# One megabyte of the last expert unit: sixteen transfers of eight partitions in place of one of 128

**Trace summary.** The page is one execution under the profiler, slowest core; times in us unless marked ns, Lnnn a source line. Parts: engine busy times, 40 slices in busy tenths (PEclk is TensorE's granted clock), DMA queues, the critical chain, the costliest instruction groups (busy, mean ns, idle before and its releaser), DMA issues.

```text
span 1468.1 us, 15803 instructions
## 1 busy us (share of the span) xinstructions
PE 1085.5 (74%) x6838; PEld 611.4 (42%) x6838; DVE 411.7 (28%) x766; ACT 338.7 (23%) x594; POOL 18.6 (1%) x38
## 2 busy tenths in 40 slices
PE   6999999999999999865566555565565666556655
PEld 3865788888989885311121111121111111111111
DVE  2657674656879863100000000000000000000001
ACT  2445563645654853000000000000000000000001
POOL 1200000000000000000000000000000000000000
PEclk9999999999999998977887887878887778788778
DMA  9989356553673588999999999999999999999996
GB/s 362 336 342 341 131 198 199 175 200 126 192 249 123 197 336 354 433 434 429 430 429 435 431 429 430 433 433 429 431 431 433 430 430 431 435 429 428 433 433 281
DMA packets 80639, 516.06 MB, mean 352 GB/s; under 512 B 6559, under 2 KB 46858, under 8 KB 63930
## 3 DMA queue, kind: packets, MB, share of 16 engines
q1 hardware_dynamic: 79024, 512.01, 85.8%
q0 software_dynamic: 1056, 2.43, 0.6%
q10 hardware_dynamic: 490, 0.61, 0.1%
HBM read 513.83 MB, written 1.07 MB: 351 GB/s over the span
## 4 chain that ended last, share of the span: by engine, by line
DMA 53%; PE 39%; DVE 6%; ACT 1%; issue 1%; SPq 0%; DVEq 0%; ACTq 0%
DMA expert_ring<-in_w_up_e 20%; DMA expert_ring<-in_w_gate_e 18%; DMA expert_ring<-in_w_down_e 15%; PE PS L613 6%; PE PS L614 6%; PE PS L615 6%; PE PS L1175 6%; PE PS L660 5%; PE PS L662 3%; PE PS L1212 2%; DVE wR L382 2%; PE PS L718 1%; PE PS L607 1%; DMA ring<-in_w_ada 1%; PE PS L687 1%
## 5 line engine op out<-in xcount | busy, mean ns | idle before, releaser
L1175 PE MATMUL PS<-expert_ring,xeT 128*32 128x512 f32 x2048 | 317.2, 777 | 227.0 <-DMA expert_ring<-in_w_up_e 124.0
L1175 PEld LDWEIGHTS PS<-expert_ring,xeT 128*32 128x32 f32 x2048 | 75.6, 137 | 464.8 <-issue 212.8
L1849 DVE TENSOR_TENSOR expert_rows<-expert_rows,PS 128x512 f32<-128x512 f32 x16 | 11.0, 687 | 807.9 <-PE PS L1175 807.9
L1212 PE MATMUL PS<-expert_ring,expert_rows 128*32 128x512 f32 x992 | 155.7, 779 | 99.4 <-DMA expert_ring<-in_w_down_e 97.1
L382 DVE TENSOR_TENSOR wR<-ring,wR 128x1024 fp32r<-128x1024 f32 x144 | 170.6, 1227 | 65.7 <-ACT wR L375 65.5
L375 ACT ACTIVATE wR<-ring 128x1024 fp32r<-128x1024 f32 x144 | 144.2, 1053 | 120.8 <-PE PS L615 120.7
L1212 PEld LDWEIGHTS PS<-expert_ring,expert_rows 128*32 128x32 f32 x992 | 38.9, 137 | 204.8 <-issue 115.2
L660 PE MATMUL PS<-hR,wR 128*128 128x512 f32 x320 | 112.6, 397 | 0.8 <-DVE wR L382 0.8
L662 PE MATMUL PS<-hR,wR 128*128 128x256 f32 x320 | 89.8, 281 | 0.0
L2209 ACT ACTIVATE selx<-PS 128x256 f32<-128x256 f32 x16 | 6.1, 383 | 329.5 <-PE PS L607 329.5
L613 PE MATMUL PS<-hR,wR 128*128 128x256 f32 x280 | 80.2, 287 | 0.8 <-DVE wR L382 0.8
(11 more groups left out here) (310 smaller groups left out, 1226.0 us busy)
## 6 DMA issues: line engine op xcount, KB each, us to landing
expert_ring<-in_w_down_e SPq DMA_DIRECT2D x30, 4096.0 KB, 44.3
expert_ring<-in_w_up_e SPq DMA_DIRECT2D x30, 4096.0 KB, 43.1
expert_ring<-in_w_gate_e SPq DMA_DIRECT2D x29, 4096.0 KB, 43.1
ring<-in_w SPq DMA_DIRECT2D x32, 1024.0 KB, 5.4
ring<-in_w_in SPq DMA_DIRECT2D x31, 1024.0 KB, 5.3
ring<-in_w_ada SPq DMA_DIRECT2D x24, 1024.0 KB, 10.2
expert_ring<-in_w_gate_e SPq DMA_DIRECT2D x5, 2048.0 KB, 12.2
ring<-in_w_out SPq DMA_DIRECT2D x8, 1024.0 KB, 11.0
```

What stands on the lines that cost most here:

```text
L1175: mm = nc.tensor.matmul(PS[32 * j:32 * j + 32, kind // 2, :], xeT[:, e // GROUP % 2, k, own], w[:, j // 2, j % 2, :, :], start=(k == 0), s ...
L1212: mm = nc.tensor.matmul(PS[32 * at:32 * at + 32, 3, :], hidT[:, c % 4, 2 * q + c // 4, :], w[c][:, 512 * half:512 * (half + 1)], start=(q ...
```

**Starting point.**

| | before |
|---|---|
| three runs, us | 1469.17, 1468.55, 1474.19 |
| profiled execution, us | 1469.92 |
| its span, us | 1468.1 |
| PE / PEld / DVE / ACT busy, share of the span | 74% / 42% / 28% / 23% |
| chain that ended last: DMA / PE / DVE / ACT | 53% / 39% / 6% / 1% |
| moved, mean over the span | 516.06 MB, 352 GB/s |
| SyncE's queue (q1): packets, MB, share of 16 engines | 79024, 512.01, 85.8% |
| ScalarE's queue (q10): packets, MB | 490, 0.61 |

**Task.**

```python
def expert_choice_ffn(h, w_router, w_gate, w_up, w_down):
    aff = jax.nn.softmax(jnp.einsum('bsd,de->bse', h, w_router).astype(jnp.float32), axis=-1)
    g, idx = lax.top_k(aff.transpose(0, 2, 1), cap)          # cap = 32 tokens of each expert
    xe = h[bidx, idx]
    hid = (jax.nn.silu(jnp.einsum('becd,edf->becf', xe, w_gate))
           * jnp.einsum('becd,edf->becf', xe, w_up))
    ye = jnp.einsum('becf,efd->becd', hid, w_down) * g[..., None].astype(h.dtype)
    return jnp.zeros_like(h).at[bidx, idx].add(ye)
...
    x = x + expert_choice_ffn(h2, w_router, w_gate, w_up, w_down)
    return rms_norm(x, norm_f_g)
```

**Modification.** Slices 4 and 5 of the last unit (1 MB, 8 KB of each of the 128 partitions) are loaded by sixteen transfers, each of eight partitions, in the place of one; all add to the same semaphore, and TensorE waits until it holds 256 instead of 16. The transfers of slices 6 and 7 come behind them, as before.

```diff
                     for sem, first, last in zip(tail_loaded, (4, 6, 7), (6, 7, 8)):
                         part = slice(first * D, last * D)
-                        sp.dma_start(expert_ring[:, FILL[b], part], src[:, part]).then_inc(sem, 16)
+                        if first > 4:
+                            sp.dma_start(expert_ring[:, FILL[b], part], src[:, part]).then_inc(sem, 16)
+                            continue
+                        for eight in range(P // 8):
+                            own = slice(8 * eight, 8 * eight + 8)
+                            sp.dma_start(expert_ring[own, FILL[b], part], src[own, part]).then_inc(sem, 16)
                     continue
@@
                             if c != 5:
-                                pe.wait_ge(tail_loaded[(c - 4) // 2 + c // 7], 16)
+                                pe.wait_ge(tail_loaded[(c - 4) // 2 + c // 7], 16 if c > 4 else 16 * (P // 8))
```

**After the run.** New time over old: 1.0069, so slower.

| | before | changed |
|---|---|---|
| median, us (lowest to highest of 6) | 1469.34 (1465.54 to 1474.19) | 1481.22 (1478.12 to 1483.39) |
| ratio, 95% interval | | 1.0069 (1.0051 to 1.0087) |
| profiled execution, us; its span, us | 1469.92; 1468.1 | 1478.12; 1476.3 |
| packets of SyncE's queue | 79024 | 79136 |

The changed kernel is slower, by 7.5 to 12.8 us (interval times 1469.34).

A forecast was written before the change was run, and what follows sets the result against it. The prediction took the DMA queue, ended by its slowest engine, as the bound. Shifts from 2.4 us forward to an end at 1471.6 us nearly cancelled, with a little for completions: 1469.6 us, range 1466.6 to 1472.2, 0.94 for within 0.5%.

The forecast's parts named there:

- the dearest case that was priced: Last unit's slices 4 and 5 on four engines: three shares more, 7.4 us, giving 1476.5 us.
- where the kernel is bound: At the kernel's end it waits for the DMA queue; the last transfer lands at 1457.86 us after 43.31 us queued.
- issue is not the limit: Sixteen more issues take about 11 us, out by 1426, some 25 us before the queue comes to them.
- how many engines take a transfer: ScalarE's 490 packets read as if each row of a small transfer went to one engine with its own completion.
- rows cut over all 16 engines: In slices 4 and 5, all engines share eight rows; only some completions are added, an estimated 0 to 1 us.
- the same eight engines with the slowest among them: Eight engines always take slices 4 and 5, carrying 2.45 us more; the end moves to about 1471.6 us.
- the same eight without it: The eight engines taking slices 4 and 5 are those idle by 1452; the end moves up to 2.4 us forward.
- a packet's time was taken as fixed: At the end, the slowest engine's share of 1 MB was priced at the earlier pace, about 2.45 us.

**Why the prediction was wrong.**

The forecast was 1469.6 us, no change; the kernel took 1481.22 us against 1469.34, a ratio of 1.0069 (1.0051 to 1.0087), and 1.0047 (1.0030 to 1.0064) when timed again. The 1481.22 us lie above even the dearest case that was priced, 1476.5 us for four engines.

**The main cause.** Several engines write to the same few partitions at the same time, eight engines to eight neighbours in each small transfer, and that slows the transfers down. In the changed kernel 0.91 of the 16 DMA engines were busy and moved 221 GB/s, where before the change 0.91 gave 373; the median 8 KB packet took 508 ns in place of 312. With the same sixteen transfers on eight engines, read from the same places, but each written to every fourth partition of the lower half (0 to 63), no 8 KB packet took over 400 ns, 0.87 of the engines moved 344 GB/s, and the ratio was 1.0009 (0.9987 to 1.0031). The end part, from TensorE's start on the second half of the last up unit to the end of the span, had grown by 6.4 us; 3.7 of these went with the neighbours, and 2.7 stayed.

**Right: where the kernel is bound, and that issue is not the limit.** The end hangs on the last unit's transfers, and sixteen issues took 5.35 us (11 had been reckoned), long before the queue came to them.

**Right: how many engines take a transfer.** From ScalarE's packets the prediction read that an eight-row transfer brings eight completions. SyncE's queue had 112 packets more, 16 x 8 in place of 16. From 1461 to 1464 us two engines (0.12 of 16) worked alone at 49 GB/s. The Trainium skill, "DMA: Bandwidth & Descriptors", section "Why a DMA increments its semaphore by 16 and not by 1", says that the largest number up to 16 that divides the outer dimensions of both sides gives the engines, and that the lowest-numbered ones are taken. By that rule all sixteen transfers lie on the same eight; the packet count agrees with eight for each. That they are the same eight shows in the trace of the kernel that writes to the lower half alone: put together by their times, its 128 packets of 8 KB lie in eight rows of sixteen, and the engine that ends last is one of these eight.

**Wrong in weight: the case that came true got too little.** The prediction let three cases nearly cancel: rows cut over all 16 engines, the same eight engines with the slowest among them, and the same eight without it. The packet count had already spoken against the first. The second came true, and its price was about right as far as it went: 2.45 us had been reckoned, and with the writes on every fourth partition of the lower half slices 4 and 5 came 2.35 us later than before the change (the end part 2.7 us longer, with the last slices' products at a granted clock of 0.50, 1.2 GHz).

**The step that failed: a packet's time was taken as fixed.** Each engine's share was priced at the pace of before, 64 KB in 2.45 us, whoever else writes beside it. That put the larger term at nothing: 3.7 of the 6.4 us, with 96 of the 128 packets of 8 KB over 400 ns where before one was. Three more runs show that it is the place written, not the number or the reads, and not the uneven load alone:

- Eight transfers of sixteen neighbours, with all 16 engines loaded alike, still took 1.0041 (1.0025 to 1.0058) of the time before, at 209 GB/s with 0.98 busy. The uneven load is not needed.
- With the eight rows read from every fourth row of HBM and written to neighbours, nothing was gained: 1.0058 (1.0027 to 1.0089).
- Sixteen thin transfers of all 128 partitions, as many and as large, took 1.0015 (0.9998 to 1.0033).

**The loss reaches transfers that were not changed.** The 2 MB ahead of the changed megabyte, issued earlier, arrived 4.2 us later. The engines do not keep step: before the change they ran out of work over some 7 us, from 0.91 busy at 1450 to 0.05 at 1457. So the first of them begin on the small transfers while the last are still on the 2 MB, and these pay too: 53 of their 128 packets of 16 KB took over 800 ns, where before the change none took over 624. With the writes kept apart, the 2 MB came at 14.63 us behind the last up unit, against 14.59 before the change.

**How near is too near.** With the eight rows on every fourth partition of both halves, the first 47 packets of 8 KB, written to partitions 0 to 63, took 309 to 316 ns. Those from 1453 to 1456, by their order the ones to 64 to 127, took 609 to 636 ns, twice as long, and the 16 KB packets beside them doubled as well (1215 to 1261 ns, from 611 to 625 up to 1451). The kernel still took 1.0051 (1.0027 to 1.0075) of the time before. With all of them in the lower half no packet of 8 KB took over 316 ns and none of 16 KB over 622. So spreading the rows of a transfer is not enough; they must also keep clear of what the other engines write. The Trainium skill, "SBUF — State Buffer", section "Door 1: The DMA port swizzle", says that four neighbouring partitions share one of 16 ports, together with the four that lie 32 further. The Trainium skill, "DMA: Bandwidth & Descriptors", section "The descriptor swizzle", gives engines 0 to 7 the partitions 0 to 63 in a transfer of 128, and the others the rest. By these pages of the Trainium skill eight neighbours are two ports for eight engines, and the second half of the spread transfers went to ports that the other eight engines were serving; the doubled packets on both sides agree. In the changed kernel, though, every one of the 16 KB packets that began after 1448 was slow (699 to 1505 ns), whatever partitions it went to. That no run here explains: where the packets are held up stays open. Open too is about 1 us between the first ratio's interval (from 7.5 us) and the 6.4 us of the end part.

**What to carry to other kernels.**

A share of bytes is priced at the pace of before only if the change leaves alone where the engines write at the same time; read the rate beside the busy share and the size of the packets: many busy engines at half the rate do not lack work. With packets of the same size it was a collision here; packets of 512 bytes gave 149 GB/s at 0.83 busy without one. To load a piece in small transfers, cut the columns and keep all 128 partitions (1.0015 here); to cut the partitions put several engines on the same few, and slowed the transfers ahead in the queue as well (1.0041 to 1.0069).

**What the runs showed of the hardware that was not expected.**

- A load that is ahead in the queue can be slowed by one behind it: 4.2 us for 2 MB, with engines that are up to 7 us apart.
- Sixteen transfers of 64 KB cost little by their number: with 112 more completions in the queue, 8 KB packets still took 309 ns.
- Issue times differ widely: SyncE took 41.24 us to issue sixteen transfers of 128 x 512 bytes, 5.35 us for sixteen of eight neighbouring rows, and 10.75 us where each of these was written to every fourth partition. What sets them no run shows.
